# Last tile of a decoder trunk's expert stage: 48 steps over 128 partitions in place of 64 over 96

## The chip, the core and the metric

One core of a Trainium2 chip runs the whole program. The metric is the device time of one execution in microseconds (us), smaller is better. A change of more than about 0.2% of this kernel's time can be told from no change.

## What is computed

One inference step of a one-layer decoder: a combined input projection, differential attention beside a pooling mixer, an output projection and a residual, and then PEER, a retrieval from 16,384 single-neuron experts. The last part is the one that matters here:

```
def blk(xb):                                     # 128 tokens
    q = (xb @ w_query).reshape(PEER_BLOCK, PEER_HEADS, 2, PEER_HALF)
    s = jnp.einsum('thcd,hcnd->thcn', q, sub_keys)
    sv, si = lax.top_k(s, PEER_TOPK)             # 16 of 128, 8 heads x 2 halves
    ...                                          # 16 of the 256 sums, per head
    gate = jax.nn.softmax(top, axis=-1)
    a = jnp.einsum('td,thkd->thk', xb, w_u[eidx])
    a = jax.nn.gelu(a, approximate=False) * gate
    return jnp.einsum('thk,thkd->td', a, w_v[eidx])
```

Every token has 128 picks (8 heads of 16), and each pick reads one row of `w_u` and one of `w_v`, 1024 floats each. There are 1024 prompt tokens, 16 learned ones ahead of them, and 32 sample tokens.

## The kernel before

The 1072 tokens lie in nine tiles of 128 rows; the ninth (`t == LAST`, number 8) holds only `ROWS8` = 48 tokens (16 of the prompt and 32 of the sample), its other rows are zeros in the input. `w_u` and `w_v` stand side by side in `in_wuv`, so that one pick is one row of 2048 floats (8 KB).

**Steps.** The expert stage of tile `t` is a loop over `k`, one pick number for all partitions at a time. In step `k`
- GpSimd (POOL) issues an indirect DMA, `gather` (L607 to L616), which reads for every partition `p` the row `idx[p, k]` into a slot of `ring`. A slot is 128 x 2048 floats, 1 MB; there are `SN` = 7 of them (`big`, `slot` and `sam` in the profile), and a gather waits until the step seven before has given its slot back;
- VectorE (DVE) forms the dot product of the first half of each row with the token's normed vector `H` in PSUM (L1680);
- ScalarE (ACT) takes the gelu (L1160), multiplies by the gate (L1172), and scales an identity matrix by the result, so that it stands on the diagonal (`diag`, L1181);
- TensorE (PE) multiplies the diagonal matrix with the second half of the rows into `Y` (L965, two matmuls of 512 columns, each of which the profile shows as two instructions), and gives the slot back.
Every third step or so of tiles 1 to 7 goes round PE (`aside`), VectorE adds it up instead (L1701).

**The next tile inside the steps.** Attention, projection and routing of tile `t + 1` are done by `a_part(k, t + 1)` between the steps of tile `t`, by the step numbers of class `Plan`. The last of it is the choice of picks: four quarters (two heads each) of ten parts, `top_part(t, q, u)`, spread by `Plan.choice` over the steps from `top` to `gate`. For tile 8 part (3, 0) is at k = 113, (3, 8) at 122, (3, 9) at 123, and the gates' softmax at `gate` = 125 and 127. GpSimd does the end of the look-up of quarters 0 to 2 (`look`), VectorE of quarter 3 (`lookup`). After part (3, 0) VectorE writes `H` (`promote`, L1670).

**The last tile.** With 48 tokens and 128 partitions the kernel folds it: partition 64 + p works for token p too, on the other half of its picks. For that it copies the second half of the picks to partitions 64 to 111 (L1580), the gates likewise (L1166, ScalarE), and `H` (L1673). Step k then handles picks k and 64 + k of each token, and there are 64 steps. `fold_id`, built on GpSimd at the start (L581 to L586), is the identity twice over, so that both partitions of a token end in the same row of `Y`. Partitions 48 to 63 and 112 to 127 belong to no token, and gather rows as well.

Every gather of the last tile waits for all of its picks: the first one waits for two counts of `idx_ready` (L612), the second of which comes behind L1580.

The DMA queue of SyncE (SP) loads masks, query tiles and residuals for the tiles ahead, and stores each finished tile (`y_out`).

## Time and profile before

| what | value |
|---|---|
| median of 3 runs | 3290.59 us (3289.42 to 3290.74) |
| the profiled execution | 3289.7 us |
| its span in the profile | 3287.7 us |
| DMA, share of 16 engines for the gathers' queue | 84.3% |
| PE, DVE, ACT, POOL busy | 83%, 71%, 40%, 37% |
| last tile, first gather's start to the end | 3113.2 to 3287.7 us |

The page gives busy shares over the whole span, which mix the head of the program (the first 15% or so, in which projections run and no expert rows are read) with the eight and a half tiles of gathers behind it. What bounds a stage is read from its own window: share of the DMA engines, who waits for whom, and the distance from one step to the next.

### The profile page before, as it was taken

The page shows a single profiled execution, that of the slowest core. Times are in us where ns is not written, and L with a number is a line of the kernel's source. Part 1 is how long each engine was busy: PE and PEld are TensorE (multiplying, and loading weights), DVE is VectorE, ACT ScalarE, POOL GpSimd, SP SyncE. Part 2 cuts the span into 40 slices and gives each one's busy share as a digit, 9 for nine tenths or more (in the row PEclk, how much of TensorE's full clock was granted, in tenths as well). Part 3 has the DMA queues.
Part 4 walks back from the last instruction along what each step waited for, and adds up shares of the span by engine and source line. Part 5 has one row for each costly group of instructions (what it writes and reads, how often), then busy time and mean ns, then how long its engine had stood idle before and what let it go on. Part 6 is the DMA issues. An engine that isn't in the chain of part 4 may idle for free.

```text
span 3287.7 us, 28452 instructions
## 1 busy us (share of the span) xinstructions
PE 2732.0 (83%) x6858; PEld 1185.8 (36%) x6858; DVE 2332.7 (71%) x5113; ACT 1322.5 (40%) x3694; POOL 1232.0 (37%) x1341
## 2 busy tenths in 40 slices
PE   7998787898779777977797879787978797869877
PEld 3444752443234223423342334233423342334311
DVE  2222449578778877887788778877887788788944
ACT  1211114544534353436443644364336443444333
POOL 0000014345334533453345334533453345334532
PEclk9999799999889988999899889989998999889999
DMA  5224439999999999999999999999999999999998
GB/s 212 83 77 160 139 109 411 397 394 420 422 417 410 421 410 419 409 421 416 416 413 421 414 417 413 421 409 418 414 421 393 420 416 421 408 408 421 395 420 368
DMA packets 185771, 1215.93 MB, mean 370 GB/s; under 512 B 22233, under 2 KB 22617, under 8 KB 46217
## 3 DMA queue, kind: packets, MB, share of 16 engines
q0 software_dynamic: 156672, 1140.92, 84.3%
q1 hardware_dynamic: 27904, 69.11, 5.9%
q10 hardware_dynamic: 1040, 4.19, 0.3%
q8 instruction: 54, 0.88, 0.1%
q14 instruction: 101, 0.82, 0.1%
HBM read 1200.28 MB, written 14.04 MB: 369 GB/s over the span
## 4 chain that ended last, share of the span: by engine, by line
PE 41%; DMA 30%; DVE 17%; ACT 4%; issue 4%; POOL 3%; DVEq 0%; SPq 0%; ACTq 0%; POOLq 0%
PE Y L965 19%; DMA big<-in_wuv,idx 18%; DMA slot<-in_wuv,idx 9%; PE S L910 5%; DVE big L1680 5%; PE S L886 4%; PE Y L676 3%; PE S L676 3%; DMA sam<-in_wuv,idx 3%; DVE work L1701 2%; DVE slot L1680 2%; DVE qpw L1494 1%; DVE sam L1680 1%; POOL big L614 1%; DVE qpw L1491 1%
## 5 line engine op out<-in xcount | busy, mean ns | idle before, releaser
L965 PE MATMUL Y<-big,diag 128*128 128x512 f32 (+1 forms) x2044 | 1046.4, 640 | 237.2 <-ACT diag L1181 228.7
L614 POOL DMA_INDIRECT big<-in_wuv,idx x622 | 607.0, 976 | 1088.9 <-PE Y L965 538.0
L1680 DVE CUSTOM_DVE_ANT_0 big<-S,big 128x1024 f32<-128x1024 f32 x622 | 759.8, 1224 | 305.2 <-DMA big<-in_wuv,idx 280.6
L1160 ACT ACTIVATE gel<-dots 128x1 f32<-128x1 f32 x1088 | 219.7, 202 | 1465.7 <-DVE dots L1680 1458.1
L965 PEld LDWEIGHTS Y<-big,diag 128*128 128x128 f32 (+1 forms) x2044 | 376.7, 197 | 822.0 <-issue 810.7
L965 PE MATMUL Y<-slot,diag 128*128 128x512 f32 (+1 forms) x1028 | 529.0, 640 | 128.4 <-ACT diag L1181 124.5
L1680 DVE CUSTOM_DVE_ANT_0 slot<-S,slot 128x1024 f32<-128x1024 f32 x311 | 380.7, 1224 | 155.0 <-DMA slot<-in_wuv,idx 140.8
L614 POOL DMA_INDIRECT slot<-in_wuv,idx x311 | 301.1, 968 | 453.6 <-PE Y L965 286.9
L1181 ACT ACTIVATE diag<-ident,amp 128x128 f32<-128x128 f32 x831 | 333.6, 401 | 27.2
L965 PEld LDWEIGHTS Y<-slot,diag 128*128 128x128 f32 (+1 forms) x1028 | 187.9, 195 | 419.7 <-issue 413.0
L965 PE MATMUL Y<-sam,diag 128*128 128x512 f32 (+1 forms) x508 | 260.9, 638 | 64.5 <-ACT diag L1181 61.6
L910 PE MATMUL S<-big,work 128*128 128x512 f32 x576 | 280.9, 592 | 0.0
L1172 ACT ACTIVATE amp<-gel,gate 128x1 f32<-128x1 f32 x895 | 263.7, 295 | 29.2 <-ACT gel L1160 0.2
L1680 DVE CUSTOM_DVE_ANT_0 sam<-S,sam 128x1024 f32<-128x1024 f32 x155 | 189.7, 1224 | 75.7 <-DMA sam<-in_wuv,idx 69.3
L614 POOL DMA_INDIRECT sam<-in_wuv,idx x155 | 151.5, 977 | 227.4 <-PE Y L965 141.3
L965 PEld LDWEIGHTS Y<-sam,diag 128*128 128x128 f32 (+1 forms) x508 | 93.1, 195 | 208.9 <-issue 205.1
L910 PEld LDWEIGHTS S<-big,work 128*128 128x128 f32 x576 | 109.2, 190 | 136.4 <-issue 136.1
L746 PE MATMUL S<-KT,qpw 64*128 64x512 f32 (+2 forms) x208 | 103.3, 595 | 45.0 <-DVEq L1358 44.8
L1494 DVE FIND_INDEX8 qpw<-qpw,work 128x8 uint32<-128x128 f32 (+1 forms) x432 | 138.0, 330 | 0.0
L1701 DVE SCALAR_TENSOR_TENSOR work<-big,amp,work 128x1024 f32<-128x1024 f32 x106 | 135.8, 1281 | 0.0
L1491 DVE MAX8 qpw<-work 128x8 f32<-128x128 f32 (+1 forms) x432 | 126.9, 329 | 5.2 <-ACTq L1147 3.0
L676 PE MATMUL Y<-big 128*128 128x512 f32 x256 | 113.2, 601 | 4.7 <-issue 4.7
(216 smaller groups left out, 2494.4 us busy)
## 6 DMA issues: line engine op xcount, KB each, us to landing
big<-in_wuv,idx POOLq DMA_INDIRECT x622, 10.3
big<-in_w_in SPq DMA_DIRECT2D x8, 1024.0 KB, 11.1
big<-in_wqT SPq DMA_DIRECT2D x4, 2048.0 KB, 7.9
slot<-in_wuv,idx POOLq DMA_INDIRECT x311, 10.4
big<-in_xT SPq DMA_DIRECT2D x9, 512.0 KB, 3.6
big<-in_x SPq DMA_DIRECT2D x9, 512.0 KB, 4.5
big<-in_mt SPq DMA_DIRECT2D x9, 512.0 KB, 5.0
qp_dram<-big SPq DMA_DIRECT2D x9, 512.0 KB
```

What stands on the lines that cost most here:

```text
L614: pool.indirect_dma_start(ring[s], None, wuv, bass.IndirectOffsetOnAxis(ap=idx[t % 2][:, k:k + 1], axis=0)).then_inc(row_landed[s], 16)
L676: mm = pe.matmul(zbank[q], hxT[par][:, c * P:(c + 1) * P], w_in_sb[:, q, c, :], start=(c == 0), stop=(c == DC - 1))
L886: mm = pe.matmul(work_bank(t)[:, m * 512:(m + 1) * 512], lhs, w_out_sb[:, c, m * 512:(m + 1) * 512], start=(c == 0), stop=(c == DC - 1), s ...
L910: mm = pe.matmul(work_bank(t)[:, q % 2 * 512:(q % 2 + 1) * 512], aT[:, c * P:(c + 1) * P], w_route[:, c, q * 512:(q + 1) * 512], start=(c ...
L965: mm = pe.matmul(Y[0:w, m * 512:(m + 1) * 512], diag[:, d * P:d * P + w], v_ring[s][:, m * 512:(m + 1) * 512], start=(k == 0), stop=(k == ...
L1160: act.activation(gel[:, s:s + 1], dots[:, s:s + 1], ACT.Gelu).then_inc(act_own, 1)
L1172: act.activation(amp[:, s:s + 1], gel[:, s:s + 1], ACT.Copy, scale=g[:, k:k + 1])\
L1181: act.activation(diag[:, d * P:d * P + w], (ident if w == P else fold_id)[:, 0:w], ACT.Copy, scale=amp[:, s:s + 1]).then_inc(diag_ready, 1)
L1491: dve.max(values[:, g, lo:lo + 8], source[:, g, :]).then_inc(dve_own, 1)
L1494: dve.max_index(indices[:, g, lo:lo + 8], values[:, g, lo:lo + 8], source[:, g, :])\
L1680: dot = dve.tensor_tensor_reduce(out=u_ring[s], in0=h_bank(t)[:, :], in1=u_ring[s], scale=1.0, scalar=0.0, op0=ALU.mult, op1=ALU.add, accu ...
L1701: dve.scalar_tensor_tensor(to, v_ring[s], amp[:, s:s + 1], to, ALU.mult, ALU.add)\
```

## The change

The last tile's 48 tokens times 128 picks are 6144 rows; over 128 partitions that is 48 steps. Partition p (0 to 47) takes picks 0 to 47 of token p, partition 48 + p picks 48 to 95, and partitions 96 to 127 share what is left (picks 96 to 127 of all 48 tokens) in two turns: steps 0 to 31 for tokens 0 to 31, steps 32 to 47 for half a share each of tokens 32 to 47. So the token that a partition works for changes once, at step 32 (`TURN8`).

PE does the spreading: a table of ones (`spread_tables`, new input `sel`, 128 x 992 floats, loaded by SP into the place of the keys `KT` behind the load of the residual) is multiplied with the picks, with the gates and with `H`. `spread` is five small matmuls with 48 partitions of input, `spread_h` two of 512 columns. `H` is now written to SBUF (`H8`) and not to PSUM; its spread for steps 0 to 31 is made at `h8` (k = 112), that for steps 32 to 47 into the other bank, `S0`, before step 0 of the last tile. VectorE reads the spread picks back from PSUM into `idx` at k = `pick8` + 2 = 123, ScalarE the spread gates in step 0. `fold_id` with its set-up and the three folding copies are gone; the diagonal matrix is made from one of two further tables, `fold8`. The plan of tile 8 ends two steps earlier (`early=2`): part (3, 0) at k = 112, (3, 9) at 121, the gates at 123 and 125.

```diff
-FOLD = 64
-ROWSF = FOLD + ROWS8
+STEPS8 = ROWS8 * PICKS // P
+REST = PICKS - 2 * STEPS8
+TURN8 = REST
...
-        self.tops = PICKS - 3 - self.top if tops is None else tops
+        self.tops = PICKS - 3 - early - self.top if tops is None else tops
         self.gate = self.top + self.tops
+        self.h8, self.pick8 = (self.top + i * self.tops // (4 * TOPU) for i in (3 * TOPU, 4 * TOPU - 1))
...
-                evac=(15, 17, 19), values=(18, 19, 20, 21))
+                evac=(15, 17, 19), values=(18, 19, 20, 21), early=2)
...
-    return PICKS if t < LAST else PICKS // 2
+    return PICKS if t < LAST else STEPS8
...
+        sel8 = [KT[0:ROWS8, P * i:P * (i + 1)] for i in range(7)]
+        fold8 = [KT[:, 7 * P + ROWS8 * i:7 * P + ROWS8 * (i + 1)] for i in range(2)]
+        H8 = KT[:, KTW:KTW + D]
...
             x_load(LAST)
+            sp.dma_start(KT[:, 0:7 * P + 2 * ROWS8], sel).then_inc(sel_in, 16)
             y_out(LAST - 1)
...
-            pool.memset(fold_id[:, :], 0.0).then_inc(pool_own, 1)
-            pool.wait_ge(pool_own, n(pool_own))
-            for base in (0, -FOLD):
-                pool.affine_select(out=fold_id[:, :], in_=fold_id[:, :], compare_op=ALU.not_equal, fill=1.0,
-                                   base=base, pattern=[[-1, ROWS8]], channel_multiplier=1).then_inc(pool_own, 1)
-                pool.wait_ge(pool_own, n(pool_own))
...
                 if t == LAST and k == 0:
-                    pool.wait_ge(idx_ready, n(idx_ready, 2))
+                    pool.wait_ge(idx_ready, n(idx_ready))
                 pool.wait_ge(row_free[s], n(row_free[s]))
...
+            def spread_h(phase, bank):
+                for m in range(2):
+                    mm = pe.matmul(bank[:, m * 512:(m + 1) * 512], sel8[5 + phase], H8[0:ROWS8, m * 512:(m + 1) * 512],
+                                   start=True, stop=True)
+                mm.then_inc(h8_ready, 1)
+
+            def spread(to, src):
+
+                pe.matmul(to[:, 0:STEPS8], sel8[0], src[0:ROWS8, 0:STEPS8], start=True, stop=False,
+                          skip_group_check=True)
+                pe.matmul(to[:, 0:STEPS8], sel8[1], src[0:ROWS8, STEPS8:2 * STEPS8], start=False, stop=False,
+                          skip_group_check=True)
+                pe.matmul(to[:, 0:REST], sel8[2], src[0:ROWS8, 2 * STEPS8:PICKS], start=False, stop=False,
+                          skip_group_check=True)
+                half = REST // 2
+                pe.matmul(to[:, REST:STEPS8], sel8[3], src[0:ROWS8, 2 * STEPS8:2 * STEPS8 + half], start=False,
+                          stop=False, skip_group_check=True)
+                return pe.matmul(to[:, REST:STEPS8], sel8[4], src[0:ROWS8, 2 * STEPS8 + half:PICKS], start=False,
+                                 stop=True, skip_group_check=True)
...
+                if t == LAST and k == at.h8:
+                    pe.wait_ge(sel_in, n(sel_in, 16))
+                    pe.wait_ge(h8_made, n(h8_made))
+                    spread_h(0, work_bank(t))
+                if t == LAST and k == at.pick8:
+                    pe.wait_ge(pick8_made, n(pick8_made))
+                    pe.wait_ge(t_free, n(t_free))
+                    spread(T[:, 0:STEPS8], pick1).then_inc(pick8_ready, 1)
+                if t == LAST and k == at.gate + 2:
+                    pe.wait_ge(gate8_made, n(gate8_made))
+                    spread(T[:, P:P + STEPS8], gate[t % 2]).then_inc(gate8_ready, 1)
...
-            for k in range(PICKS // 2):
-                g_step(LAST, k, ROWS8, PICKS // 2)
+            for k in range(STEPS8):
+                if k == 0:
+                    pe.wait_ge(s_free, n(s_free))
+                    spread_h(1, S0)
+                g_step(LAST, k, ROWS8, STEPS8)
...
                 if k == 0 and w < P:
-                    act.activation(g[FOLD:ROWSF, 0:PICKS // 2], g[0:ROWS8, PICKS // 2:], ACT.Copy).then_inc(act_own, 1)
+                    act.wait_ge(gate8_ready, n(gate8_ready))
+                    act.activation(g[:, 0:STEPS8], T[:, P:P + STEPS8], ACT.Copy).then_inc(act_own, 1)
...
-                act.activation(diag[:, d * P:d * P + w], (ident if w == P else fold_id)[:, 0:w], ACT.Copy,
+                act.activation(diag[:, d * P:d * P + w], (ident if w == P else fold8[k // TURN8])[:, 0:w], ACT.Copy,
...
+                    if t == LAST:
+
+                        dve.wait_ge(picked, n(picked, 3))
+                        dve.sem_inc(pick8_made, 1)
+                        return
...
-                    if t == LAST and q == 3:
-
-                        dve.wait_ge(picked, n(picked, 3))
-                        dve.tensor_copy(idx[t % 2][FOLD:ROWSF, 0:PICKS // 2], idx[t % 2][0:ROWS8, PICKS // 2:])\
-                            .then_inc(dve_own, 1)
-                        dve.wait_ge(dve_own, n(dve_own))
-                        dve.sem_inc(idx_ready, 1)
...
-                    dve.sem_inc(gate_ready, 1)
+                    dve.sem_inc(gate_ready if t < LAST else gate8_made, 1)
+                if t == LAST and k == at.pick8 + 2:
+                    dve.wait_ge(pick8_ready, n(pick8_ready))
+                    dve.tensor_copy(idx[t % 2][:, 0:STEPS8], T[:, 0:STEPS8]).then_inc(dve_own, 1)
+                    dve.wait_ge(dve_own, n(dve_own))
+                    dve.sem_inc(idx_ready, 1)
...
-                H = h_bank(t)
+                H = h_bank(t) if t < LAST else H8
                 dve.scalar_tensor_tensor(H[:, :], x1n, r2, g2w[:, :], ALU.mult, ALU.mult).then_inc(dve_own, 1)
                 dve.wait_ge(dve_own, n(dve_own))
                 if t == LAST:
-                    dve.tensor_copy(H[FOLD:ROWSF, :], H[0:ROWS8, :]).then_inc(dve_own, 1)
-                    dve.wait_ge(dve_own, n(dve_own))
+                    dve.sem_inc(h8_made, 1)
...
+                if t == LAST and k % TURN8 == 0:
+                    dve.wait_ge(h8_ready, n(h8_ready))
+                H = S0 if t == LAST and k >= TURN8 else h_bank(t)
...
-                    if t < LAST - 1:
+                    if t < LAST:
...
+def spread_tables():
+
+    who = np.zeros((2, P), np.int64)
+    who[:, 0:ROWS8] = who[:, ROWS8:2 * ROWS8] = np.arange(ROWS8)
+    who[0, 2 * ROWS8:] = np.arange(REST)
+    who[1, 2 * ROWS8:] = REST + np.arange(REST) % (ROWS8 - REST)
+    one = np.zeros((2, P, ROWS8), np.float32)
+    for i in range(2):
+        one[i, np.arange(P), who[i]] = 1
+    table = np.zeros((P, 7 * P + 2 * ROWS8), np.float32)
+    half = 2 * ROWS8 + REST // 2
+    for i, (phase, lo, hi) in enumerate(((0, 0, ROWS8), (0, ROWS8, 2 * ROWS8), (0, 2 * ROWS8, P), (1, 2 * ROWS8, half),
+                                         (1, half, P), (0, 0, P), (1, 0, P))):
+        table[0:ROWS8, P * i + lo:P * i + hi] = one[phase, lo:hi].T
+    for i in range(2):
+        table[:, 7 * P + ROWS8 * i:7 * P + ROWS8 * (i + 1)] = one[i]
+    return table
```

VectorE before, from the second look-up of quarter 3 on (part (3, 9) of tile 8 at k = 123, the folding copy, then the dot products of steps 124 and 125, L1680, and the gates):

```order
L1508 TENSOR_TENSOR work<-maskw,iota 128x512
L1514 TENSOR_TENSOR work<-work,qpw 128x512
L1517 TENSOR_REDUCE maskw<-work 128x32
L1571 SCALAR_TENSOR_TENSOR maskw<-maskw 128x32
L1574 CAST idx<-maskw 128x32
L1580 COPY idx<-idx 48x64
L1680 ISA slot,dots<-S,slot 128x1024
L1680 ISA dots 128x1
L1680 ISA sam,dots<-S,sam 128x1024
L1680 ISA dots 128x1
L1649 TENSOR_TENSOR gate<-qpw 128x128
```

VectorE now, from the same look-up on (now at k = 121; L1725 is the dot product, the CAST the picks from PSUM):

```order
L1548 TENSOR_TENSOR work<-maskw,iota 128x512
L1554 TENSOR_TENSOR work<-work,qpw 128x512
L1557 TENSOR_REDUCE maskw<-work 128x32
L1611 SCALAR_TENSOR_TENSOR maskw<-maskw 128x32
L1725 ISA big,dots<-S,big 128x1024
L1725 ISA dots 128x1
L1725 ISA big,dots<-S,big 128x1024
L1725 ISA dots 128x1
L1687 TENSOR_TENSOR gate<-qpw 128x128
L1706 CAST idx<-T 128x48
L1725 ISA slot,dots<-S,slot 128x1024
```

Two dot products (steps 122 and 123) and the gates' first instruction now stand between the end of the look-up and the writing of `idx`, where before the two copies into `idx` followed at once; on the other hand the look-up stands two steps further ahead.

PE before, from step 121 of tile 7 (first row) to step 0 of the last tile (the row with 48 partitions out):

```order
L965 MATMUL Y<-slot,diag 128x512 x2
L965 MATMUL Y<-big,diag 128x512 x4
L965 MATMUL Y<-slot,diag 128x512 x2
L965 MATMUL Y<-sam,diag 128x512 x2
L965 MATMUL Y<-big,diag 128x512 x4
L965 MATMUL Y<-slot,diag 48x512 x2
```

PE now, from step 125 of tile 7 to step 0 of the last tile (`KT` holds the tables and `H8`):

```order
L1001 MATMUL Y<-sam,diag 128x512 x2
L885 MATMUL T<-gate,KT 128x48
L887 MATMUL T<-gate,KT 128x48
L889 MATMUL T<-gate,KT 128x32
L892 MATMUL T<-gate,KT 128x16
L894 MATMUL T<-gate,KT 128x16
L1001 MATMUL Y<-big,diag 128x512 x4
L879 MATMUL S<-KT 128x512 x2
L1001 MATMUL Y<-slot,diag 48x512 x2
```

PE spreads the gates behind step 125 and the second `H` (L879) ahead of step 0 of the last tile; the same five small matmuls with the picks (`maskw`) in place of `gate` stand behind step 121, and the first `H` behind step 112. Each is a wait in PE's queue, with the matmuls of the next steps behind it.

## Rows read from the trace of the kernel before

**Rows 1.** The page, parts 1 and 2: span, DMA share, GB/s by slice.
```profile
span 3287.7 us, 28452 instructions
...
DMA  5224439999999999999999999999999999999998
GB/s 212 83 77 160 139 109 411 397 394 420 422 417 410 421 410 419 409 421 416 416 413 421 414 417 413 421 409 418 414 421 393 420 416 421 408 408 421 395 420 368
```

**Rows 2.** Busy time by window: last tile, tile 6, end of tile 7.
```profile
core 0: us, PE busy (x) PEld busy (x) DVE busy (x) ACT busy (x) POOL busy (x), PEclk, DMA share, GB/s
3140.00:3190.00 50.00, 37.95 (x82) 8.62 (x82) 23.59 (x39) 16.56 (x60) 18.48 (x20) 1.00 1.01 422
...
2700.00:2750.00 50.00, 40.21 (x88) 15.18 (x86) 42.49 (x121) 18.05 (x60) 29.92 (x33) 1.00 1.01 420
...
3050.00:3100.00 50.00, 41.50 (x86) 16.38 (x85) 46.76 (x137) 17.66 (x58) 31.39 (x37) 0.93 1.00 408
```

**Rows 3.** Timeline of VectorE: first and last of 34 dot products, last tile.
```profile
3194.80 1.23 DVE L1680 CUSTOM_DVE_ANT_0 big<-S,big 128x1024 f32<-128x1024 f32 x1 [1.25 <-DMA big<-in_wuv,idx]
...
3276.78 1.22 DVE L1680 CUSTOM_DVE_ANT_0 big<-S,big 128x1024 f32<-128x1024 f32 x1 [1.27 <-DMA big<-in_wuv,idx]
```

**Rows 4.** DMA issues from 2890 to 2930 us: the residual's load.
```profile
work<-in_x SPq DMA_DIRECT2D x1, 512.0 KB, 7.3
```

**Rows 5.** Timeline of POOL: last gather of tile 7, first and fifth of the last.
```profile
3104.11 0.94 POOL L614 DMA_INDIRECT big<-in_wuv,idx  x1 [0.30 <-issue]
3113.19 0.94 POOL L614 DMA_INDIRECT slot<-in_wuv,idx  x1 [8.15 <-DVEq L1583]
...
3119.37 0.94 POOL L614 DMA_INDIRECT sam<-in_wuv,idx  x1 [0.78 <-PE Y L965]
```

**Rows 6.** Windows of 1 us behind the last gather of tile 7.
```profile
3112.00:3113.00 1.00, 1.00 (x3) 0.19 (x1) 0.65 (x4) 0.00 (x0) 0.00 (x0) 1.00 0.99 418
3113.00:3114.00 1.00, 0.14 (x1) 0.00 (x0) 0.95 (x1) 0.00 (x0) 0.81 (x1) 1.00 0.36 148
3114.00:3115.00 1.00, 0.00 (x0) 0.00 (x0) 1.00 (x3) 0.62 (x3) 0.69 (x2) 1.00 0.62 98
3115.00:3116.00 1.00, 0.57 (x2) 0.36 (x3) 0.81 (x4) 0.78 (x3) 0.69 (x2) 1.00 0.62 139
```

**Rows 7.** Timeline of VectorE: `promote`, then the end of the look-up.
```profile
3082.40 2.01 DVE L1670 SCALAR_TENSOR_TENSOR S<-work,sm,g2w 128x1024 f32<-128x1024 f32 x1
3084.45 1.23 DVE L1673 COPY S<-S 48x1024 f32<-48x1024 f32 x1
...
3112.13 0.19 DVE L1571 SCALAR_TENSOR_TENSOR maskw<-maskw 128x32 f32<-128x32 f32 x1
...
3112.68 0.19 DVE L1580 COPY idx<-idx 48x64 int32<-48x64 int32 x1
```

**Rows 8.** Line 1701, VectorE, SBUF to SBUF: least, median, longest ns.
```profile
L1701 DVE SCALAR_TENSOR_TENSOR work<-big,amp,work x106: 1278/1281/1346, 831.8 to 2996.2; 128x1024 f32<-128x1024 f32 x106
```

**Rows 9.** Windows of 2 us behind `promote`.
```profile
3088.00:3090.00 2.00, 1.91 (x3) 0.91 (x4) 1.97 (x4) 0.62 (x3) 0.31 (x1) 0.50 1.00 418
...
3092.00:3094.00 2.00, 2.00 (x3) 0.66 (x2) 1.93 (x7) 0.51 (x3) 1.36 (x2) 0.52 0.88 365
3094.00:3096.00 2.00, 2.00 (x6) 0.95 (x5) 1.97 (x7) 0.61 (x3) 0.58 (x1) 1.00 0.90 258
```

**Rows 10.** Timeline of PE: the steps around `promote`.
```profile
3088.09 3.75 PE L965 MATMUL Y<-slot,diag 128*128 128x512 f32 x4 [4.33 <-ACT diag L1181]
...
3096.20 1.88 PE L965 MATMUL Y<-slot,diag 128*128 128x512 f32 x4
```

**Rows 11.** Line 754: small matmuls of 48 columns.
```profile
L754 PE MATMUL T<-KT,qpw x16: 272/290/307, 2815.4 to 2895.3; 64*128 64x48 f32 x16
```

**Rows 12.** Timeline of ScalarE: first of two table loads around the gates' exponential.
```profile
3118.07 1.28 ACT L1154 ACT_TABLE_LOAD   x1
```

**Rows 13.** Timeline of POOL at the program's start.
```profile
2.07 0.59 POOL L584 TENSOR_SCALAR_AFFINE_SELECT fold_id<-fold_id 128x48 f32<-128x48 f32 x2
5.05 1.90 POOL L595 TENSOR_TENSOR big<-big 128x1024 f32<-128x1024 f32 x1 [2.39 <-DMA big<-in_xT]
```

More of the change, by code:

```diff
@@ L105, in __init__ @@
     def __init__(self, head0=1, headw=8, scores=(0, 1, 4, 5), scale=(5, 9), exp=(5, 9), combine=(11, 12),
-                 flip=(11, 13, 13), evac=(13, 15, 15), values=(15, 16, 17, 18), tops=None):
+                 flip=(11, 13, 13), evac=(13, 15, 15), values=(15, 16, 17, 18), tops=None, early=0):
         self.head0, self.headw, self.scores, self.scale, self.exp = head0, headw, scores, scale, exp
@@ L236, in build @@
         ident = sb("ident", P)
-        fold_id = sb("fold_id", ROWS8)
         diag = sb("diag", DN * P)
@@ L433, in build @@
         sum_ready = sem("sum_ready")
+        sel_in = sem("sel_in")
+        h8_made, h8_ready = sem("h8_made"), sem("h8_ready")
+        pick8_made, pick8_ready = sem("pick8_made"), sem("pick8_ready")
+        gate8_made, gate8_ready = sem("gate8_made"), sem("gate8_ready")
         sum2_ready, sum2_read = sem("sum2_ready"), sem("sum2_read")
@@ L636, in look @@
                     pool.tensor_tensor(pick1[:, ks], pick1[:, ks], pairs3[:, q, 1, :, 0], ALU.add).then_inc(pool_own, 1)
-                if u == 8:
+                if u == 8 and t < LAST:
                     pool.tensor_copy(idx[t % 2][:, ks], pick1[:, ks]).then_inc(pool_own, 1)
-                pool.wait_ge(pool_own, n(pool_own))
+                if u < 8 or t < LAST:
+                    pool.wait_ge(pool_own, n(pool_own))
                 if u == 8:
@@ L643, in _ @@
             for t in range(TILES):
-                for k in range(PICKS if t < LAST else PICKS // 2):
+                for k in range(steps_of(t)):
                     gather(t, k)
@@ L1208, in _ @@
                     a_part(k, t + 1)
-            for k in range(PICKS // 2):
+            for k in range(STEPS8):
                 g_step(LAST, k, ROWS8)
@@ L1679, in g_step @@
                 dve.wait_ge(row_landed[s], 16 * (use + 1))
-                dot = dve.tensor_tensor_reduce(out=u_ring[s], in0=h_bank(t)[:, :], in1=u_ring[s],
+                if t == LAST and k % TURN8 == 0:
+                    dve.wait_ge(h8_ready, n(h8_ready))
+                H = S0 if t == LAST and k >= TURN8 else h_bank(t)
+                dot = dve.tensor_tensor_reduce(out=u_ring[s], in0=H[:, :], in1=u_ring[s],
                                                scale=1.0, scalar=0.0, op0=ALU.mult, op1=ALU.add,
@@ L1779, in _ @@
                 turn(t + 1)
-            for k in range(EARLY, PICKS // 2):
+            for k in range(EARLY, STEPS8):
                 g_step(LAST, k)
-            finish(ROWS8, (LAST * PICKS + PICKS // 2 - 1) % SN)
+            finish(ROWS8, (LAST * PICKS + STEPS8 - 1) % SN)
 def rotary_table():
```

6 lines of the change are left out of this document (3 added, 3 removed).

## Prediction

> **What bounds the kernel now.** The page comes first: from slice 7 on the DMA engines are busy at 9 tenths or more and move about 420 GB/s, while no compute engine is full [rows 1]. The windows say the same of each stage: in the last tile DMA share 1.01 at 422 GB/s with VectorE at 24 us and PE at 38 us of 50, and in tile 6, with all partitions at work, 1.01 at 420 GB/s [rows 2]. A share of 1.01 is a full one. Then the timeline of VectorE for the last tile: between the first and the last of 34 dot products lie (3276.78 - 3194.80) / 33 = **2.484 us per step**, and VectorE sat idle for 1.25 us before each, until the gather's data had landed [rows 3]. One gather is 1 MB (1,048,576 bytes), which at 422 GB/s takes 2.485 us: a step costs its bytes and nothing else. So the last tile's time is its number of gathers, useful or not, times 2.484 us.
>
> The second view is GpSimd's timeline at the hand-over: after the last gather of tile 7 it waited 8.15 us for the picks of the last tile [rows 5], and the 1 us windows show what that did: the queue lasted until 3113, then the DMA share was 0.36, 0.62 and 0.62 for three microseconds [rows 6]. That is a hole of 0.64 + 0.38 + 0.38 = 1.40 us. By the bytes moved (148, 98 and 139 of 421 GB/s) it is 2.1 us.
>
> **The change, part by part.** All of it is made against the profiled execution, 3289.7 us (span 3287.7 and 2.0 around it), which is 0.9 us under the median of 3290.59.
>
> (1) *64 gathers become 48.* 16 x 2.484 = **-39.7 us**, all on the path, since the end of the program hangs on the last landing, and the tail behind it (dot, gelu, gate, diagonal, two matmuls, copy, store) is the same. The dot product, the diagonal of 48 columns and the matmuls keep their shapes, so each engine's work per step stays under 2.484 us (PE 38 of 50 us is 1.9 us per step [rows 2]). What could differ is the price of a gather: today partitions 48 to 63 and 112 to 127 hold padding tokens, which by the code all come to the same values and so ask for the same row; afterwards all partitions ask for their own. In tile 6 all 128 do so already, at 420 GB/s against 422 [rows 2]; that is 0.012 us per step, 0.6 us for 48, inside what the view can tell. I take 0; bounds 0 and +2, should a step be 0.04 us dearer.
>
> (2) *The table load.* 128 x 992 x 4 = 507,904 bytes on SP's queue, behind the residual's load. That load of 512 KB took 7.3 us to land among the gathers [rows 4], and the engines have no free share there, so its bytes push the gathers back: 507,904 / 421 GB/s = **+1.2 us**. Bounds 0 (should it fall into a hole) and +1.2. Its tables are wanted 70 steps later, so nobody waits for it. SP is idle there and has only the store of tile 7 behind it.
>
> (3) *The picks come earlier or later?* VectorE is the engine that decides it: 46.8 of the 50 us from 3050 to 3100 [rows 2]. The look-up ended at 3112.3 [rows 7]. Now two dot products fewer stand ahead of it (2 x 1.3 = 2.6 us). `promote` writes to SBUF, and the copy of 1.23 us is gone. The write to PSUM took 2.01 us [rows 7], the nearest row with the same operands but SBUF out 1.28 us [rows 8]: together 1.23 + 0.73 = 1.96 us less. Of the 3.2 us in which VectorE was idle in that window, between none and all is filled by work that comes two steps sooner. The look-up so ends at 3104.5 to 3107.7. Behind it now stand two dot products (2.6), the gates' first instruction and gaps (0.5) and the copy from PSUM (0.2): picks at 3107.8 to 3111.0 in place of 3113.1. PE's five small matmuls, ten instructions of at most 0.29 us [rows 11], run beside the two dot products. From the first gather's start to full rate it took 2.8 us (3113.2 to 3116), so data flow again by 3110.6 to 3113.8, and the queue, pushed back by the table load, lasts to 3114.2. The slot for the first gather is that of step 121, given back some 4 us before. I take the hole as closed, **-1.4 us**; bounds 0 and -2.1.
>
> On the 0.73 us a rule of the Trainium skill speaks against the rows. It gives VectorE's access overhead as about 60 ns on SBUF and 125 ns on PSUM ("Perfetto Trace Analysis", section Optimizing Scalar/DVE Operations). By it the write to SBUF would save 0.07 us, and the picks would come 0.7 us later, which would still end the hole. The rows show ten times that difference, though for two instructions that differ in more than the output, so the measurement decides.
>
> (4) *The dip behind `promote`.* VectorE's long block there left PE idle for 4.33 us, after which the granted clock was 0.50 and one step's four matmuls took 3.75 us, where they take 1.88 at full clock [rows 9, 10]. Slots came back late, and the DMA share fell to 0.88 and 0.90 for 2 us each: 0.24 + 0.20 = 0.44 us [rows 9]. With 1.96 us less on VectorE and with `spread_h` (four instructions, 1.88 us at full clock) where PE sat idle, I take the dip as gone, **-0.4 us**; bounds 0 and -1.0 (by the GB/s).
>
> (5) *The hand-over on PE and ScalarE.* The gates' exponential, with its two table loads of 1.28 us [rows 12], now falls between the diagonals of steps 124 and 125 and not behind 126, so three slots come back late, those of steps 125 to 127; ahead of step 0 PE has 1.88 us of `spread_h`, next to a wait for `Y` that it has anyway. From the rows: the diagonal of 125 comes some 4 us after that of 124. By then four new gathers, 9.9 us of DMA work, are queued. The slack is 2 to 4 us. I take 0; bounds 0 and +3.
>
> (6) *GpSimd's set-up of `fold_id`* ended 2.39 us before the first input had landed [rows 13], and its loss gains 0. The copies of gates (ScalarE) swap one small instruction for another: 0.
>
> **Sum:** -39.7 + 1.2 - 1.4 - 0.4 = -40.3 us, so 3249.4 for a profiled execution and **3250.3 us** from the median. The bounds: -39.7 - 2.1 - 1.0 = -42.8 (3247.8) and -39.7 + 1.2 + 2 + 3 = -33.5 (3257.1).
>
> **The rivals.**
> *The hole stays or opens again later* (picks late because VectorE, PE and VectorE now hand over twice, or ring slots late by (5)). For: VectorE has no slack to speak of there, and the chain is longer. Against: the two steps and 1.96 us gained. Hole and dip back, 3252.1, with up to 2 us on top: 3253.
> *PE falls to its lower level, 1.2 GHz,* at the new waits. Rows 9 and 10 show it here after 4.33 us without work: granted clock 0.50 of 2.4 GHz. A step's four matmuls then take 3.75 us, more than the 2.484 of a gather, so every such step costs the ring 1.3 us; three of them, less what the queue hides, give some 3 to 4 us: 3254. Against it: the three waits for picks and gates are each expected under 2 us. In the last tile itself the clock is 1.00 at 38 of 50 us busy [rows 2], and nothing there changes. The Trainium skill has the rule, a clock gate that halves the clock after PE has sat idle ("TensorE: Matmul & The Clock Gate", section What's actually happening), and this trace agrees.
> *The table load finds a hole or the steps gain a little:* 3248.5.
> *A gather's price follows its distinct rows, not its bytes; this is the side on which the kernel gets slower.* The pad partitions' repeated row would be nearly free today, and the change would not do what it says: no work less, only differently packed. 64 x 2.484 = 159.0 us today; with the other terms at -0.6 the kernel is no faster from 159.6 / 48 = 3.33 us per step on, and slower by 0.2% (6.6 us) from 3.46 us. At 3.5 us it would be 168.0 - 159.0 - 0.6 = +8.4: 3299 us. For it speaks only that nothing shows distinct rows in the last tile; against it tile 6 with 128 distinct picks at 420 GB/s.
>
> **How the numbers follow.** Forecast 0.70, hole or ring 0.16, PE's clock 0.07, the faster one 0.04, dear gathers 0.03 (of which 0.01 reaches slower, 0.01 no change). The first three and the faster one lie between 3247 and 3256, which is the range; it leaves out the last microsecond of the upper bound, for which three mishaps must meet. A measurement of this kernel can tell 0.2%, 6.6 us, from no change. Faster 0.98, same 0.01, slower 0.01.
>
> **What would show it.** Right: 16 gathers and 16 MB fewer; dot products of the last tile 2.48 us apart, each behind a wait for its landing; GpSimd's wait for the picks shorter than 8.15 us by 2 to 5 us and no 1 us window under 0.9 in DMA share there; `promote` near 1.3 us; clock 1.00 behind step 112. Wrong: steps of over 2.55 us (dear gathers), a DMA share under 0.8 for several microseconds around the last steps of tile 7 (hole or ring), PE at 0.50 there (clock), or VectorE no longer waiting for landings in the last tile.

## The result, and the profile after

The changed kernel took 3247.41 us in the median of four runs (3242.4 to 3250.14), against 3290.66 us; the ratio is 0.9865, interval 0.9848 to 0.9882. By that ratio the gain is 44.4 us, so 3246.2 us, just under the lower end of my range of 3247 to 3256, where 40.3 us less were forecast. The interval of the ratio reaches from 38.8 to 50.0 us and so holds the forecast. Two further measurements of the same kernel (below) gave 0.9885 (0.987 to 0.9901) and 0.9881 (0.9864 to 0.9897), gains of 37.8 and 39.1 us. Over all twelve runs the median is 3249.1 us (3242.4 to 3253.4). That the first figure fell outside the range was the spread of the runs, and not a term of the sum; what the traces show of the terms is another matter, and one of them was wrong.

The page after, parts 1, 2 and 3 (lines as in [rows 1]):

```profile
span 3245.8 us, 28248 instructions
...
DMA  6224429999999999999999999999999999999998
GB/s 215 79 83 154 146 102 410 382 384 415 421 420 413 418 413 421 410 417 414 416 416 417 418 418 413 418 410 418 419 414 406 420 420 415 409 410 420 414 405 370
DMA packets 183610, 1199.66 MB, mean 370 GB/s; under 512 B 21992, under 2 KB 22376, under 8 KB 46104
```

The shape is that of before, with 16.27 MB less: 16 gathers (16.78 MB) gone, the table (0.51 MB) added. Busy time in the last tile, then the same as [rows 9] behind `promote`:

```profile
core 0: us, PE busy (x) PEld busy (x) DVE busy (x) ACT busy (x) POOL busy (x), PEclk, DMA share, GB/s
3140.00:3190.00 50.00, 39.13 (x84) 8.86 (x84) 24.66 (x40) 16.56 (x61) 18.69 (x20) 1.00 1.01 422
```

```profile
3088.00:3090.00 2.00, 1.23 (x3) 0.68 (x4) 1.93 (x9) 0.61 (x3) 1.43 (x2) 1.00 1.00 418
...
3092.00:3094.00 2.00, 1.98 (x6) 0.69 (x5) 1.90 (x6) 0.84 (x3) 0.98 (x3) 1.00 0.99 414
3094.00:3096.00 2.00, 1.30 (x4) 0.47 (x3) 1.90 (x8) 0.90 (x3) 1.31 (x3) 1.00 1.01 422
```

The last tile runs as in [rows 2], full DMA engines at 422 GB/s. The dip of [rows 9] is gone, and the granted clock is 1.00 where it was 0.50. The timeline of VectorE, first and last of 34 dot products of the last tile, as [rows 3]:

```profile
3155.72 1.22 DVE L1725 CUSTOM_DVE_ANT_0 slot<-S,slot 128x1024 f32<-128x1024 f32 x1 [1.26 <-DMA slot<-in_wuv,idx]
...
3237.68 1.23 DVE L1725 CUSTOM_DVE_ANT_0 big<-S,big 128x1024 f32<-128x1024 f32 x1 [1.22 <-DMA big<-in_wuv,idx]
```

(3237.68 - 3155.72) / 33 = 2.484 us per step, the figure of before, with 128 partitions asking for rows of their own. Now the hand-over: GpSimd's timeline (as [rows 5]), the windows of 1 us there ([rows 6]), and VectorE's timeline ([rows 7]):

```profile
3103.45 0.94 POOL L618 DMA_INDIRECT big<-in_wuv,idx  x1 [1.09 <-PE Y L1001]
3111.02 0.94 POOL L618 DMA_INDIRECT slot<-in_wuv,idx  x1 [6.63 <-DVEq L1708]
3114.02 0.94 POOL L618 DMA_INDIRECT big<-in_wuv,idx  x1 [2.07 <-PE Y L1001]
```

```profile
3107.00:3108.00 1.00, 1.00 (x2) 0.00 (x0) 1.00 (x3) 0.00 (x0) 0.00 (x0) 0.50 1.04 434
3111.00:3112.00 1.00, 1.00 (x2) 0.34 (x1) 1.00 (x1) 0.00 (x0) 0.94 (x1) 0.50 0.43 180
3112.00:3113.00 1.00, 1.00 (x2) 0.34 (x1) 1.00 (x3) 0.79 (x3) 0.00 (x0) 0.50 0.69 131
3113.00:3114.00 1.00, 1.00 (x3) 0.44 (x2) 0.25 (x2) 0.98 (x2) 0.00 (x0) 0.90 0.65 180
```

```profile
3079.22 1.67 DVE L1713 SCALAR_TENSOR_TENSOR KT<-work,sm,g2w 128x1024 f32<-128x1024 f32 x1
...
3106.34 0.19 DVE L1611 SCALAR_TENSOR_TENSOR maskw<-maskw 128x32 f32<-128x32 f32 x1
...
3110.48 0.21 DVE L1706 CAST idx<-T 128x48 int32<-128x48 f32 x1 [1.15 <-PE T L894]
```

The look-up ended at 3106.5, inside the 3104.5 to 3107.7 that I had worked out. But the hole (the stretch behind tile 7's last gather in which the DMA engines run short of work) did not close: 0.57 + 0.31 + 0.35 = 1.23 us, where it was 1.40. The picks came at 3110.7, after a wait of 1.15 us for PE, and the second gather of the last tile waited another 2.07 us for its ring slot. PE's timeline there:

```profile
3101.22 1.96 PE L1001 MATMUL Y<-big,diag 128*128 128x512 f32 x4 [0.90 <-ACT diag L1221]
3105.40 2.80 PE L1001 MATMUL Y<-slot,diag 128*128 128x512 f32 x4 [2.23 <-ACT diag L1221]
3108.13 0.66 PE L885 MATMUL T<-maskw,KT 48*128 48x48 f32 x2
...
3110.37 5.09 PE L1001 MATMUL Y<-big,diag 128*128 128x512 f32 x8
```

PE had been idle for 2.23 us ahead of step 121, then held its half clock (0.50 in the window from 3107) for most of that step, the spread and part of the two steps behind it.

**A ruler for what is smaller than the spread.** The runs of one kernel lie 10 us apart, so terms of 1 or 2 us can't be read from times. Up to the middle of tile 7 every kernel here moves the same data, but for the table of 0.51 MB that the new kernel loads at about 2910 us. So I count, in each trace, from the moment at which 1100 MB have been moved in all (2993 to 3001 us; from the totals of the DMA view by window) to the start of the last tile's first gather, and from there to the end. The bytes of the table count towards the mark, so a row of the new kernel has them, 1.2 us per load, in its sum whether or not the load held a gather up:

| trace | mark to first gather | first gather to end | sum |
|---|---|---|---|
| before | 116.8 | 174.5 | 291.3 |
| change, three traces | 116.2, 115.4, 115.5 | 134.8, 134.4, 134.6 | 251.0, 249.8, 250.1 |
| before, 48 steps | 116.5 | 134.6 | 251.1 |
| change, 32 steps | 114.7 | 94.4 | 209.1 |
| before, early plan | 113.7 | 176.9 | 290.6 |
| before, no copy of H | 115.7 | 173.5 | 289.2 |
| change, plan not early | 119.6 | 133.4 | 253.0 |
| change, table three times | 118.5 | 135.0 | 253.5 |
| change, same row for 32 | 115.2 | 134.5 | 249.7 |
| change, PE kept busy | 115.4 | 135.0 | 250.4 |

The three traces of the change differ by up to 1.2 us in the sum, which I take as the ruler's uncertainty; every other row is a single trace. By it the change gains 291.3 - 250.3 = 41.0 us. A mark that leaves the table out, the landing of the 960th gather (of 1088 before, 1072 now; counted in the packets of the gathers' queue), comes behind the load: from it to the end are 336.3 us before, and 295.1, 293.8 and 294.7 in the three traces of the change, 41.8 us less.

### The profile page after: what moved, and what is told of

Its sections match the earlier page's. It is cut to its first block, busy times and chain, and to the rows that moved or that the text cites. A ratio compares the mean times of both kernels' runs of the same rounds, so it can differ in the third digit from the quotient of the medians.

```text
span 3245.8 us, 28248 instructions
## 1 busy us (share of the span) xinstructions
PE 2694.3 (83%) x6822; PEld 1173.8 (36%) x6822; DVE 2311.2 (71%) x5079; ACT 1309.0 (40%) x3646; POOL 1218.1 (38%) x1319
## 4 chain that ended last, share of the span: by engine, by line
PE 41%; DMA 31%; DVE 16%; ACT 4%; issue 4%; POOL 3%; DVEq 0%; SPq 0%; ACTq 0%; POOLq 0%; PEldq 0%
PE Y L1001 19%; DMA big<-in_wuv,idx 18%; DMA slot<-in_wuv,idx 8%; DMA sam<-in_wuv,idx 5%; PE S L935 5%; DVE big L1725 5%; PE S L911 4%; PE Y L681 3%; PE S L681 3%; DVE work L1746 2%; DVE slot L1725 2%; DVE qpw L1534 1%; DVE sam L1725 1%; POOL big L618 1%; DVE qpw L1531 1%
## 5 line engine op out<-in xcount | busy, mean ns | idle before, releaser
L1001 PE MATMUL Y<-big,diag 128*128 128x512 f32 (+1 forms) x2008 | 1016.6, 634 | 235.5 <-ACT diag L1221 227.6
L618 POOL DMA_INDIRECT big<-in_wuv,idx x613 | 596.8, 974 | 1071.1 <-PE Y L1001 513.7
L1725 DVE CUSTOM_DVE_ANT_0 big<-S,big 128x1024 f32<-128x1024 f32 x613 | 748.6, 1224 | 295.3 <-DMA big<-in_wuv,idx 270.8
L1001 PEld LDWEIGHTS Y<-big,diag 128*128 128x128 f32 (+1 forms) x2008 | 369.0, 196 | 800.0 <-issue 789.4
L1001 PE MATMUL Y<-slot,diag 128*128 128x512 f32 (+1 forms) x1008 | 519.2, 640 | 130.4 <-ACT diag L1221 126.8
L1725 DVE CUSTOM_DVE_ANT_0 slot<-S,slot 128x1024 f32<-128x1024 f32 x306 | 374.7, 1224 | 152.2 <-DMA slot<-in_wuv,idx 139.1
L1725 DVE CUSTOM_DVE_ANT_0 sam<-S,sam 128x1024 f32<-128x1024 f32 x153 | 187.3, 1224 | 71.4 <-DMA sam<-in_wuv,idx 65.4
```

The lines of the kernel that those rows point to most:

```text
L618: pool.indirect_dma_start(ring[s], None, wuv, bass.IndirectOffsetOnAxis(ap=idx[t % 2][:, k:k + 1], axis=0)).then_inc(row_landed[s], 16)
L1001: mm = pe.matmul(Y[0:w, m * 512:(m + 1) * 512], diag[:, d * P:d * P + w], v_ring[s][:, m * 512:(m + 1) * 512], start=(k == 0), stop=(k == ...
L1725: dot = dve.tensor_tensor_reduce(out=u_ring[s], in0=H[:, :], in1=u_ring[s], scale=1.0, scalar=0.0, op0=ALU.mult, op1=ALU.add, accum_out=do ...
```

## The experiments

**The change again, twice.** Nothing edited.

> The changed kernel again, for a tighter figure; its four first runs lie between 3242.4 and 3250.1 us. Theory A (the gathers' bytes, and about 2 us that the shorter promote gives back): 3247 to 3249.5 in the median, 41 to 43.5 us under the kernel before, and the last tile from its first gather's start to the end 39.7 us shorter than before. Rival B (something in the last tile itself is cheaper too): under 3246, 45 us or more gained, and steps of the last tile under 2.46 us apart. Rival C (the spread of the runs is all there is to explain): single runs again 5 us or more apart, with a median within 2 us of my 3250.3.

> The changed kernel a third time, to settle its median against the spread of single runs (3242.4 to 3253.4 in eight so far, and 3281.2 to 3295.4 for the kernel before). Theory C (the spread explains the distance between the first figure, 3247.4, and my 3250.3): a median between 3247 and 3251. Theory B (the first figure was right and something more was gained): under 3246.

Measured: 3249.97 us (3247.79 to 3253.43) and 3249.25 us (3247.09 to 3251.81), with the kernel before at 3290.25 (3281.24 to 3295.35, 17 runs) and 3287.85 us. Rival C holds and B falls. Where the spread comes from stands in the traces: the head of the program and tile 0, which no edit touches but for GpSimd's set-up of `fold_id`, are not equally fast. In the three traces of the change the first gather of all is issued at 472.4, 473.1 and 476.6 us, and from there to the end are 2773.4, 2772.9 and 2773.4 us. After 2000 us this kernel with 32 steps had moved 688.40 MB, and the kernel before with the early plan 685.35 MB, 3 MB or 7 us of gathers apart. The totals of the DMA view from 0 to 2000 us, first of the one, then of the other:

```profile
DMA packets 112164, 688.40 MB, mean 344 GB/s; under 512 B 14044, under 2 KB 14428, under 8 KB 36188
```

```profile
DMA packets 111742, 685.35 MB, mean 343 GB/s; under 512 B 13995, under 2 KB 14379, under 8 KB 36139
```

**The number of steps alone,** in the old kernel:

```diff
 def steps_of(t):
-    return PICKS if t < LAST else PICKS // 2
+    return PICKS if t < LAST else 48
```

(and the loops of the last tile on each engine from `PICKS // 2` to 48).

> The kernel before with the last tile's loop cut at 48 of its 64 steps and nothing else changed (the last 16 picks of each fold are left out, so the sample's and the last prompt tokens' expert sums lack a quarter of their terms). It isolates the number of steps from the hand-over. Theory A: 16 x 2.484 = 39.7 us less than before, 3250.9, and the changed kernel 1 to 3 us faster than this one. Rival B (cheaper gathers in the changed kernel): the same 39.7 here, but the changed kernel over 4 us faster than this one, through its steps. A rival in which the tail hides part of the steps: less than 38 us here.

Measured: 3251.22 us (3247.05 to 3253.83), ratio 0.9885 (0.9871 to 0.9899), by the ruler 40.2 us less than before, of which 39.9 behind the first gather. So the change's gain is, to within 1 us, that of 16 gathers fewer; the table and the spreading cost about what the missing copy of `H` and the early plan give back.

**16 steps fewer in the new kernel:**

```diff
-    return PICKS if t < LAST else STEPS8
+    return PICKS if t < LAST else 32
```

(and the loops of the last tile likewise.)

> The changed kernel with the last tile cut at 32 of its 48 steps (the picks of the last 16 steps are left out). It prices 16 steps in which all 128 partitions ask for rows of their own. Theory A: another 39.7 us, 3207 to 3210. Rival (the price follows the distinct rows, so a step here costs up to 3.3 us): up to 53 us less, under 3200. The slope against the 48-step kernel, divided by 16, is the price of one gather.

Measured: 3205.8 us (3204.33 to 3212.26). From the first gather to the end 94.4 us against 134.6: 40.2 / 16 = 2.51 us per gather with 128 different askers. The median lies 1.2 us under the expected 3207, inside the spread of the runs, and part of the 40.2 is a hand-over that went better in this trace (see the experiment on PE below). A price of 3.3 us is excluded.

**The same row for a quarter of the partitions:**

```diff
-        table[0:ROWS8, P * i + lo:P * i + hi] = one[phase, lo:hi].T
+        if i not in (2, 3, 4):
+            table[0:ROWS8, P * i + lo:P * i + hi] = one[phase, lo:hi].T
```

> The changed kernel with partitions 96 to 127 taken out of the table for picks and gates: they all gather row 0 with gate 0 (a quarter of the last tile's picks is left out), so that 32 partitions ask for one row, as in the kernel before. If a gather's price is its bytes: from the last tile's first gather to the end 134.6 us as in the change (134.4 and 134.8), steps 2.48 us apart. If a repeated row is cheap, as the slower rival had it: up to 48 x 0.6 = 29 us less. If a repeated row is dear (many readers of one place): longer.

Measured: 3247.78 us (3244.85 to 3248.68), 134.5 us from the first gather to the end. Its window in the last tile reads as the change's:

```profile
3140.00:3190.00 50.00, 39.38 (x85) 8.86 (x84) 24.65 (x40) 16.78 (x62) 18.75 (x20) 1.00 1.01 422
```

Between 3156 and 3208 us its dot products lie 2.485 us apart. A repeated row is neither cheap nor dear (here it is row 0 in every step, where before it was, as the code has it, one row per step). With this the rival on the slower side is gone: a gather costs its 1 MB, whoever asks.

**The table's price:**

```diff
-            sp.dma_start(KT[:, 0:7 * P + 2 * ROWS8], sel).then_inc(sel_in, 16)
+            for at in (0, 2096, 3088):
+                sp.dma_start(KT[:, at:at + 7 * P + 2 * ROWS8], sel).then_inc(sel_in, 16)
```

(and PE waits for all three.)

> The changed kernel, with the table of ones loaded three times, once into its place and twice into unused columns beside it (two loads of 507,904 bytes more). If the load pushes the gathers back by its bytes, the stage from the same amount of data moved in tile 7 to the end gets 2 x 1.2 = 2.4 us longer (252.8 where the change had 250.4). If loads fall into holes or go beside the gathers for nothing: 250.4, no difference.

Measured: 3252.58 us (3248.68 to 3253.41); by the ruler 253.5 us, 3.2 us more than the change for two loads. But the ruler can't decide this one. The loads land before its mark and count towards it, so 2.4 of the 3.2 us would stand there had the loads cost nothing, and the expectation of 250.4 for that case was wrong. Counting gathers decides it. From the landing of the 940th to that of the 960th, between which the table is loaded, are 51.7 to 51.8 us in the four traces of the old kernel and its variants, 52.9 to 53.0 us in the seven with one load, and 55.4 us in the one with three: 1.2 us per load. The load pushes the gathers back by its bytes. What is left of the 3.2 us, 0.7 from the 960th gather to the end, is what traces of the change differ by there.

**The early plan alone,** in the old kernel (`early=2` and nothing else):

```diff
-        self.tops = PICKS - 3 - self.top if tops is None else tops
+        self.tops = PICKS - 3 - early - self.top if tops is None else tops
```

> The kernel before with only the plan of tile 8 ending two steps earlier (early = 2), folding and all else as before. Theory A: the picks are ready 2.5 to 5 us sooner than at 3113.1, as nothing stands between the look-up and its copies, the hole in the DMA share behind tile 7's last gather (1.4 us by the share, 2.1 by the bytes) closes, and the kernel is 1 to 2.5 us faster than before. Rival: the hole only moves, since the ring's slots come back late when the look-up is pressed together, and the time is within 0.5 us of before.

Measured: 3287.96 us (3283.61 to 3296.66, 12 runs), ratio 0.9995 (0.9986 to 1.0005), no difference that can be told; by the ruler 0.7 us less. The first gather is 3.1 us sooner, and the end comes 2.4 us later behind it. GpSimd's timeline shows what took the place of the wait for the picks:

```profile
3109.24 0.94 POOL L614 DMA_INDIRECT big<-in_wuv,idx  x1 [1.09 <-PE Y L965]
3114.43 0.94 POOL L614 DMA_INDIRECT slot<-in_wuv,idx  x1 [4.26 <-PE Y L965]
3119.45 0.94 POOL L614 DMA_INDIRECT big<-in_wuv,idx  x1 [4.08 <-PE Y L965]
```

Both gathers now wait for ring slots. The look-up's parts stand ahead of the dot products of steps 121 to 123, these run later, and so do the diagonals, PE's matmuls and the slots that they give back. A second cause stands beside it in this trace and isn't separated from it: PE's granted clock was 0.50 from 3112.5 to 3119.3 us, and the eight instructions of steps 122 and 123 took 5.60 us, where eight take 3.7 at full clock. Its windows of 5 us show the hole a little later, 0.06 x 5 + 0.19 x 5 = 1.25 us:

```profile
3115.00:3120.00 5.00, 4.57 (x6) 2.02 (x7) 3.31 (x8) 3.98 (x10) 0.92 (x2) 0.57 0.94 390
3120.00:3125.00 5.00, 5.00 (x13) 2.28 (x12) 4.16 (x9) 4.07 (x12) 2.53 (x4) 1.00 0.81 277
```

**The plan not early,** in the new kernel (`early=0` in place of 2):

```diff
-                evac=(15, 17, 19), values=(18, 19, 20, 21), early=2)
+                evac=(15, 17, 19), values=(18, 19, 20, 21), early=0)
```

> The changed kernel with the plan of tile 8 ending where it did before (early = 0). The picks then come after steps 124 and 125's dots, about 3 us later (two dots of 1.3 us and what VectorE idles); the first gather starts 118.5 us behind the 1100 MB mark in place of 115.5. If the early plan only moves the loss (as the kernel before with the early plan showed, 290.6 against 291.3), the stage is 251 us, within 1 us of the change's 250.3. If it pays in full here: 253.3.

Measured: 3253.99 us (3248.51 to 3255.94), by the ruler 253.0 us: 2.7 more, nearly in full. The first gather waited 11.14 us, and the queue ran empty for over three microseconds:

```profile
3111.00:3112.00 1.00, 0.83 (x8) 0.73 (x7) 1.00 (x3) 0.66 (x3) 0.00 (x0) 1.00 0.08 33
3112.00:3113.00 1.00, 0.62 (x2) 0.41 (x3) 0.80 (x4) 0.75 (x4) 0.00 (x0) 1.00 0.02 8
3113.00:3114.00 1.00, 1.00 (x4) 0.46 (x3) 0.87 (x1) 0.38 (x1) 0.73 (x1) 1.00 0.00 0
```

With the longer way of the picks, over PE and back, the two steps are worth what they are not in the old kernel.

**VectorE's time as the currency,** old kernel without L1673:

```diff
-                    dve.tensor_copy(H[FOLD:ROWSF, :], H[0:ROWS8, :]).then_inc(dve_own, 1)
```

> The kernel before without the folding copy of H (L1673): the dot products of partitions 64 to 111 in the last tile then work on stale numbers. It takes 1.23 us off VectorE behind promote and nothing else. If VectorE's chain to the picks sets when the last tile begins, its first gather starts 1.2 us sooner, measured from the moment at which 1100 MB have been moved: 115.5 us in place of 116.8 and 116.5, and the stage from that moment to the end is 290 us in place of 291.3. If it only moves lost time about within the hand-over: first gather sooner, end unchanged within 0.5 us.

Measured: 3287.75 us (3283.25 to 3290.58), ratio 0.999 (0.9981 to 1.0); by the ruler the first gather is 1.1 us sooner and the sum 2.1 us less. The 1.23 us show at the first gather as VectorE's chain would have it. The rest is at the ruler's limit; this trace also differs from that of before in that PE's clock stayed at 1.00 behind `promote`.

**PE kept busy ahead of the spread:**

```diff
+                if t == LAST and k in (at.pick8 - 1, at.pick8):
+                    for m in range(2):
+                        pe.matmul(O[:, :], sel8[5], H8[0:ROWS8, m * 512:(m + 1) * 512], start=True, stop=True)
                 if t == LAST and k == at.pick8:
```

> The changed kernel with two more matmuls of 512 columns, into the unused bank O, behind step 120 of tile 7 and two behind step 121, ahead of the wait for the picks; they keep PE at work where it waited 2.2 us and its granted clock fell to 0.50. Theory (the lower clock is what makes VectorE wait 1.15 us for the spread picks, 3110.5 in place of 3109.3): clock 1.00 at the spread, its ten instructions in about 1.3 us in place of 2.3, and the first gather about 1 us earlier after the look-up's end. Rival (PE then comes to the spread later than before, since four instructions take 1.9 us): no earlier, or later by 1 us, with the clock up.

Measured: 3249.07 us (3248.43 to 3249.99), by the ruler 250.4 us, no change. The small matmuls took 0.37 us a pair in place of 0.6:

```profile
3108.45 1.98 PE L986 MATMUL O<-KT 48*128 48x512 f32 x4
3110.27 0.32 PE L885 MATMUL T<-maskw,KT 48*128 48x48 f32 x2
3110.43 0.38 PE L887 MATMUL T<-maskw,KT 48*128 48x48 f32 x2
```

What the clock gave, the added matmuls took (the spread began at 3110.3, where step 121's own matmuls were done at 3108.5), and VectorE's wait was 1.00 us in place of 1.15. So this run doesn't say what the clock is worth. Two other traces do, in which the kernel up to there is the changed one but for the numbers in its table: the one with the same row for 32 partitions, and the one with 32 steps. In both PE waited 2.23 and 2.22 us ahead of step 121, as in the change, but its clock stayed at 1.00. The timelines of PE, VectorE and GpSimd in the first of them, step 121 and the start of the spread, the writing of the picks, the first two gathers:

```profile
3107.79 1.96 PE L1001 MATMUL Y<-slot,diag 128*128 128x512 f32 x4 [2.23 <-ACT diag L1221]
3109.68 0.42 PE L885 MATMUL T<-maskw,KT 48*128 48x48 f32 x2
...
3111.86 0.21 DVE L1706 CAST idx<-T 128x48 int32<-128x48 f32 x1
...
3112.40 0.94 POOL L618 DMA_INDIRECT slot<-in_wuv,idx  x1 [5.62 <-DVEq L1708]
3113.74 0.94 POOL L618 DMA_INDIRECT big<-in_wuv,idx  x1 [0.41 <-PE Y L1001]
```

| trace | clock at 0.50 near the spread | VectorE's wait for the picks | second gather's wait for its slot | hole by the share |
|---|---|---|---|---|
| change | from 3106.4, for 7 us | 1.15 us | 2.07 us | 1.23 us |
| change again | from 3107.2, for 7 us | 1.04 | 2.17 | 0.73 |
| change, third | from 3110.4, for 3 us | 0.92 | 0.68 | 0.88 |
| same row for 32 | never | none | 0.41 | 0.44 |
| 32 steps | never | none | 0.41 | 0.31 |

The spread stands at the same place in all five. At full clock it is done 0.8 us before VectorE asks for the picks (3111.0 and 3111.7 in the lines above), VectorE doesn't wait, and the second gather hardly does. In the first trace of the change step 121 took 2.80 us in place of 1.96 and the spread 2.3 in place of 1.3, 1.9 us together: the 0.8 and the wait of 1.15 us. So it is the half clock, on step 121, the spread and the two steps behind it, that makes VectorE wait, and that makes the second gather wait for its slot where it lasts 7 us. By the ruler it is worth some 0.6 to 1.5 us (249.7, and 209.1 + 39.7 = 248.8, against 250.3), an estimate near the ruler's limit. Why the clock falls after that wait in some traces and not in others stays open.

## Why the prediction was right or wrong

- **The bound and term (1), the 16 gathers:** right. 39.9 us measured for the count of steps alone, 2.484 us per step in both kernels, the same for own and repeated rows.
- **Term (2), the table:** right, +1.2 us per load between the 940th and the 960th gather.
- **Term (3), the picks and the hole, is the step of the mechanism that failed.** The look-up's end was right (3106.5), and so was the sooner start of the first gather. "I take the hole as closed" was wrong: by the share it cost 1.23, 0.73 and 0.88 us in the three traces of the change in place of 1.40, a gain of 0.2 to 0.7 where I put 1.4. I had costed the spread at full clock and with PE free at once (and read [rows 11] as "at most 0.29 us", which is their median; the longest is 0.31). It began at 3108.1, behind step 121, on a PE at half clock, took 2.3 us where it takes 1.3 at full clock, and the picks came at 3110.7, near the late end of what I gave (3111.0). And I looked at the slot of the first gather alone; the second waited 2.07 us for its own. In the two traces in which the clock stayed up, the hole was 0.44 and 0.31 us, so most of the forecast gain came there, though not all. A further cause is shown by the early plan in the old kernel: work pulled ahead of dot products on VectorE hands the slots back later, 3.1 us sooner in and 2.4 us of it given back, some of that by the clock.
- **Term (4), the dip:** it went, as told (no copy, clock at 1.00, full share). But 0.44 us is by the share; by the bytes (393, then 420 GB/s, from 3075 to 3105) it is 1.9 us. Nor is the dip a fixed part of the old kernel. Its clock was at 0.50 for 7 us behind `promote` in the two traces that have the dip (before, early plan), for 3 us in the one with 48 steps, which has none (420 GB/s), and never in the one without the copy, which has none either (421 GB/s). Those two have a larger hole at the first gather instead. Dip and hole look like one loss, seen in two places: VectorE's chain sets when the picks are there, and the queue has until then what it has. So the sum counted part of it twice: with the dip gone the gathers run ahead, and the queue is empty sooner than the 3114.2 that term (3) gave it. Taken together, (3) and (4) were forecast at -1.8; the ruler gives 41.0 - 39.9 + 1.2 = 2.3 us, and the mark at the 960th gather 41.8 - 39.9 = 1.9 us. The sum is right and the split wrong, which is in part luck.
- **Term (5), the hand-over:** 0 was right to within the ruler; from the first gather to the end the change (134.6) equals the old kernel with 48 steps (134.6).
- **The write to SBUF** was worth next to nothing, and the 0.73 us were a wrong reading of the rows. `promote` writes to PSUM in eight other tiles of the kernel before, and seven of these take 1.29 us; into SBUF it took 1.29 us in the second trace of the change, 1.67 in the first and 2.01 with the plan not early. What sets the length is GpSimd. Here are the plan not early, then the change again:

```profile
3080.74 1.17 POOL L630 TENSOR_TENSOR work<-work,qpw 128x512 bf16<-128x512 bf16 x1
3080.99 2.01 DVE L1713 SCALAR_TENSOR_TENSOR KT<-work,sm,g2w 128x1024 f32<-128x1024 f32 x1
...
3079.18 1.16 POOL L630 TENSOR_TENSOR work<-work,qpw 128x512 bf16<-128x512 bf16 x1
3080.28 1.29 DVE L1713 SCALAR_TENSOR_TENSOR KT<-work,sm,g2w 128x1024 f32<-128x1024 f32 x1
```

In the first pair GpSimd's instruction goes on until 3081.91, 0.9 us into `promote`, and `promote` ends 1.1 us behind it; in the second it ends 0.06 us into `promote`. In all traces `promote` ends 1.1 us behind such an instruction that overlaps it by more than 0.2 us, whatever it writes to; in the trace of before that made 2.01 us, in that of the change 1.67. So the 1.96 us of terms (3) and (4) were the 1.23 us of the copy and, in these two traces, 0.34 us by the accident of when GpSimd ran. Between the two places of the output lie 0.01 us (1.294 and 1.286). The estimate of 0.07 us from the Trainium skill ("Perfetto Trace Analysis", section Optimizing Scalar/DVE Operations) was nearer to that than the comparison of rows that I let decide.
- **The rivals.** "Hole stays" happened in its mechanism, without its price, since the dip went. PE's lower clock happened at the spread. It came not behind a wait for picks or gates, which I had expected under 2 us, but behind the wait of 2.23 us for step 121's diagonal matrix; waits of that length for diagonals (2.23 and 2.29 us, at 3111 and 3115) stand in the trace of before too, there at a clock of 1.00, and I had not looked at them. I gave this rival 3 to 4 us, and it was worth some 0.6 to 1.5. Dear gathers: excluded. The changed kernel's time, 3249.1 us over twelve runs, is 1.2 us from the forecast of 3250.3.
- **The range was made wrong, and that is the step by which the first figure missed it.** Its lower end stood 3.3 us under the forecast, from bounds on terms in one trace, and the spread of the medians was put at nothing without a reason. Three runs of before within 1.3 us made me think that a median was good to that. Single runs of the kernel before span 3281.2 to 3295.4 us, so a comparison of four with four is good to some 5.6 us either way (the interval 0.9848 to 0.9882), more than all my small terms together, and the range should have held that too. The failure of term (3) would have made the kernel slower than forecast, not faster; it did not cause the miss.

What is not settled: why PE's clock falls for 7 us, for 3 us or not at all behind the same waits (4.33 us behind `promote` in the traces of before and of 48 steps, 2.23 us ahead of step 121 in those of the change); and the 1 us by which leaving out the copy gained more than its length.

## What to carry to other kernels

Where every step waits for its transfer to land, count transfers, useful or not: packing 6144 rows into 48 full gathers instead of 64 was worth 16 x 2.484 us and nothing else of size. A hole in front of such a stage isn't closed by having its addresses sooner if the buffers that the addresses need are given back by the work that was pushed behind; follow the second and third buffer too. Price a new piece of work on PE that stands behind a wait at both of its clocks. Before two lengths of one instruction are put down to where it writes, look at the same line in other tiles and at what the other engines did meanwhile. And before a term of 1 us is put into a range, ask how far two medians of the same kernel lie apart; for terms below that, measure inside the trace from a mark that both kernels reach with the same work done, and make sure that what is to be priced doesn't move the mark.

## What the runs showed of the hardware

- 32 partitions that gather one and the same 8 KB row, or 32 rows of their own: 422 GB/s and 2.48 us per MB in both.
- A load of 0.51 MB beside a saturated queue of gathers put them back by its bytes: 20 gathers took 51.7 us without it, 52.9 with one and 55.4 with three.
- Traces of programs that do the same work up to there, but for the set-up of `fold_id`, differ by up to 3 MB in what they had moved by 2000 us. The times of single runs span 11 us (the change, 12 runs) and 14 us (before), with a mean granted clock of 0.936 to 0.951 throughout.
- After the same wait of 2.23 us PE's granted clock fell to 0.50 in the three traces of the change and stayed at 1.00 in two others.
- A fp32 scalar-tensor-tensor of 128 x 1024 with two tensors from SBUF took 1.29 us into PSUM and 1.29 us into SBUF. It took up to 2.01 us into either when a bf16 tensor-tensor of GpSimd (1.17 us) was still at work for its first 0.3 to 0.9 us, and then ended 1.1 us behind that one.
